# Attention of a hybrid mixer block: values ahead of the next unit's turning, result copy ahead of the scaling

**Profiler page.** How to read it: one execution, slowest core, us unless ns; L and a number is a source line. 1 busy time by engine, 2 the same in 40 slices (tenths; PEclk the granted TensorE clock), 3 DMA queues, 4 the chain that set the end, 5 groups by cost and what they waited for, 6 DMA issues and landing times.

```text
span 1480.4 us, 20446 instructions
## 1 busy us (share of the span) xinstructions
PE 1413.7 (95%) x7737; PEld 1156.2 (78%) x7737; DVE 724.8 (49%) x1022; ACT 550.1 (37%) x861; POOL 608.2 (41%) x291
## 2 busy tenths in 40 slices
PE   5989999999998999999999999999999999999997
PEld 1579667899986888778678888878877888887886
DVE  7664557893936887448875111133356121110122
ACT  4572543322315777634322222222222222223222
POOL 2362112160426553474344444444443444443442
PEclk9999999999999999999999999999999999999999
DMA  9762101414104545432323333333323433332332
GB/s 335 256 221 60 40 29 40 132 32 140 45 27 112 142 131 145 143 98 87 127 78 93 96 98 90 99 89 93 102 86 110 117 99 92 99 92 79 93 96 89
DMA packets 236447, 156.63 MB, mean 106 GB/s; under 512 B 10531, under 2 KB 221873, under 8 KB 236251
## 3 DMA queue, kind: packets, MB, share of 16 engines
q1 hardware_dynamic: 234387, 148.70, 33.2%
q10 hardware_dynamic: 1992, 6.99, 1.4%
HBM read 147.25 MB, written 8.81 MB: 105 GB/s over the span
## 4 chain that ended last, share of the span: by engine, by line
PE 81%; DVE 9%; SPq 3%; ACT 2%; DMA 2%; issue 2%; POOL 1%; DVEq 0%; ACTq 0%
PE ps L1909 33%; PE ps L1914 17%; PE ps L2070 11%; PE ps L2073 5%; PE ps L2230 2%; PE ps L2207 2%; PE ps L2168 2%; PE ps L2086 1%; SPq L527 1%; DMA rpad<-zpad 1%; PE ps L2115 1%; PE ps L2127 1%; DMA raw<-in_ktab 1%; PE ps L2210 1%; POOL hb_lo L1226 1%
## 5 line engine op out<-in xcount | busy, mean ns | idle before, releaser
L1127 POOL TENSOR_TENSOR w_lo<-raw,w_hi 128x1024 fp32r<-128x1024 f32 x152 | 371.4, 2443 | 473.1 <-ACT w_hi L704 473.1
L1909 PE MATMUL ps<-hb_hi,w_hi 128*128 128x512 f32 x768 | 303.8, 396 | 10.1 <-DVE g_t L1812 5.4
L1909 PE MATMUL ps<-hb_lo,w_hi 128*128 128x512 f32 x768 | 301.9, 393 | 0.0
L704 ACT ACTIVATE w_hi<-raw 128x1024 fp32r<-128x1024 f32 x152 | 160.1, 1053 | 178.5 <-PE ps L1914 171.6
L1914 PE MATMUL ps<-hb_hi,w_lo 128*128 128x512 f32 x768 | 194.0, 395 | 0.0
L1147 POOL TENSOR_TENSOR w_lo<-raw,w_hi 128x1024 fp32r<-128x1024 f32 x21 | 88.1, 4197 | 226.6 <-ACT w_hi L860 226.6
L1909 PEld LDWEIGHTS ps<-hb_hi,w_hi 128*128 128x128 f32 x768 | 145.7, 190 | 44.6 <-DVE hb_lo L1777 7.6
L1914 PEld LDWEIGHTS ps<-hb_hi,w_lo 128*128 128x128 f32 x768 | 145.9, 190 | 32.7 <-issue 2.5
L1909 PEld LDWEIGHTS ps<-hb_lo,w_hi 128*128 128x128 f32 x768 | 146.0, 190 | 29.8
L2070 PE MATMUL ps<-ha_hi,w_hi 128*128 128x512 f32 (+2 forms) x432 | 164.2, 380 | 3.7 <-ACT w_hi L860 3.4
L2070 PE MATMUL ps<-ha_lo,w_hi 128*128 128x512 f32 (+2 forms) x432 | 161.6, 374 | 0.0
(11 more groups left out here) (279 smaller groups left out, 2088.1 us busy)
## 6 DMA issues: line engine op xcount, KB each, us to landing
raw<-in_ffn_w_gu SPq DMA_DIRECT2D x88, 512.0 KB, 3.8
ada1x<-in_ada_w SPq DMA_DIRECT2D x32, 512.0 KB, 3.9
raw<-in_ffn_w_down SPq DMA_DIRECT2D x32, 512.0 KB, 4.1
raw<-in_w_in SPq DMA_DIRECT2D x22, 512.0 KB, 4.0
ada<-in_ada_w SPq DMA_DIRECT2D x4, 2048.0 KB, 21.9
raw<-in_w_out SPq DMA_DIRECT2D x16, 512.0 KB, 4.2
raw<-in_ffn_w_down SPq DMA_DIRECT2D x16, 384.0 KB, 3.5
raw<-in_ktab SPq DMA_DIRECT2D x8, 512.0 KB, 6.4
```

Of the source, the lines that this page charges most:

```text
L704: act.activation(w_hi[:, b, :], raw[:, b, :], ACT.Copy).then_inc(hi_done, 1)
L1127: pool.tensor_tensor(w_lo[:, b, :], raw[:, b, :], w_hi[:, b, :].bitcast(F32), ALU.subtract).then_inc(lo_done, 1)
L1909: pe.matmul(dst, w_hi[:, b, k * P:(k + 1) * P], x, start=start and i_ == 0 and n == 0, stop=False)
```

**Starting point.**

| what | value |
|---|---|
| time, median of 3 | 1478.46 us |
| profiled execution: its own time, its span | 1482.41 us, 1480.4 us |
| TensorE matmul busy in the span | 1413.7 us (95%) |
| VectorE, ScalarE, GpSimd busy in the span | 49%, 37%, 41% |
| 530 to 570 us (inside attention): TensorE, VectorE, ScalarE busy | 39.23, 33.03, 29.73 us of 40 |
| 530 to 570 us: granted TensorE clock | 1.00 |

**Computes.**

```python
def row_step(args):                      # one grid row of queries, 8 heads of 64
    q_r, r = args
    rs = jnp.clip(r - kr // 2, 0, rows - kr)
    k_blk = lax.dynamic_slice_in_dim(kg, rs, kr, axis=2)[:, :, :, kc]
    v_blk = lax.dynamic_slice_in_dim(vg, rs, kr, axis=2)[:, :, :, kc]
    s_loc = jnp.einsum('bhnqd,bhrnkd->bhnqrk', q_r, k_blk).astype(jnp.float32) * scale
    ...
    s_loc = jnp.where(valid, s_loc + bias[None].astype(jnp.float32), NEG_INF)
    s_ctx = jnp.einsum('bhnqd,bhcd->bhnqc', q_r, kcx).astype(jnp.float32) * scale
    s = jnp.concatenate([s_loc.reshape(B, H, n_cb, NA_COL_BLOCK, n_loc), s_ctx], axis=-1)
    p = jax.nn.softmax(s, axis=-1)
    ...
    return (jnp.einsum('bhnqrk,bhrnkd->bhnqd', p_loc, v_blk)
            + jnp.einsum('bhnqc,bhcd->bhnqd', p_ctx, vcx))
```

**Change tried.** On TensorE round n becomes `scores(n)`, `values(n-2)`, `turn(n-1)`. On VectorE the result copy of unit n-2 moves from behind the scaling of unit n to a place between the maxima and the scaling of unit n. No instruction is added or removed, and every wait keeps its semaphore and value. ScalarE's order is the same.

```diff
@@ VectorE, in the loop over n, behind the maxima @@
-                    for e in range(2):
-                        dve.wait_ge(exp_ok, 2 * n + e + 1)
-                        link(dve.reciprocal(arec[:, n % 2, e:e + 1], asum[:, n % 2, e:e + 1]))
-                        dve.tensor_scalar(pr[:, n % 2, e, 0:L + CTX], pr[:, n % 2, e, 0:L + CTX], arec[:, n % 2, e:e + 1], None, ALU.mult).then_inc(nrm_ok, 1)
                 if n >= 2:
                     hp, (rb, cb, _, _, _) = (n - 2) // 8, BLOCKS_Q[(n - 2) % 8]
                     dve.wait_ge(pv_done, n - 1)
                     dve.tensor_copy(p_q[:, hp, rb * HALF:(rb + 1) * HALF].rearrange("p (r b c) -> p b r c", b=4, c=16)[:, cb],
                                     ps[:, 7, 0:P].rearrange("p (r c) -> p r c", c=16)).then_inc(ot_free, 1)
+                if n < 32:
+                    for e in range(2):
+                        dve.wait_ge(exp_ok, 2 * n + e + 1)
+                        link(dve.reciprocal(arec[:, n % 2, e:e + 1], asum[:, n % 2, e:e + 1]))
+                        dve.tensor_scalar(pr[:, n % 2, e, 0:L + CTX], pr[:, n % 2, e, 0:L + CTX], arec[:, n % 2, e:e + 1], None, ALU.mult).then_inc(nrm_ok, 1)
@@ TensorE @@
             for n in range(34):
                 if 1 <= n < 32:
                     scores(n)
+                if n >= 2:
+                    values(n - 2)
                 if 1 <= n <= 32:
                     turn(n - 1)
-                if n >= 2:
-                    values(n - 2)
```

**Estimate beforehand.** TensorE bounds attention before; then a loop of values, turn and ScalarE's copies makes 31 rounds of 5.1 us, 23.6 us more, less about 3.5 us at the first values: about 20 us slower, 1498.5 us, range 1491 to 1505 us.

**Effect.** Change in run time: +1.7%.

The changed kernel took 1503.51 us (median of 4 runs, 1502.54 to 1505.62) against 1478.62 us for the kernel before beside it: ratio 1.0171, 95% interval 1.0158 to 1.0184, 24.9 us slower. The profiled execution took 1502.54 us with a span of 1500.4 us. Its span is only 20.0 us above that of the profile before, because that execution (1482.41 us) was itself 4 us above its median and began the first scores at 459.1 us, where this one began them at 455.0 us. So stretches are compared from the first scores on, not by the ends of the spans.

What follows compares the result with a forecast made beforehand.

Steps and rivals of the forecast that it cites:

- TensorE bounds attention before: Attention, old order: TensorE busy 39.23 of 40 us between 530 and 570 us; 31 rounds take 134.4 us, 4.34 us each.
- A loop of values, turn and copies that the scores do not cover: Attention rounds: values 1.46, turn 2.04, copies 1.50 us and two hand-overs of 0.05 us; scores cover only about 1.07 us.
- the next unit's exponentials would not hold the copies up: ScalarE in attention: the next unit's exponentials end before the turn does, so they should not delay the copies.
- The moved result copy on VectorE: VectorE in attention: the moved result copy finds the values nearly done and lies off the loop; no size given.
- A round of 5.1 us: Attention: each round takes 5.1 us against 4.34 us; 31 rounds are 158 us, 23.6 us more than 134.4 us.
- The first values gain 3.5 us: Start of attention: first values need only unit 0's copies, ending at 472.5 us, instead of starting at 476.1 us.
- The end as before: After attention: the output projection follows the last values in order, so about 20 us of loss reach the end.
- The way to the other side: Attention: copies start early enough to hide behind scores, values fill turn waits; end about 1470 us; faster by over 0.2%: 0.06.
- the 10.3 us in 15 waits: TensorE's transposes, old order: turns had waited 10.3 us in 15 waits for ScalarE, places that values could fill.

**Why the change made the kernel slower, and where the prediction was off.**

The change made the kernel 24.9 us slower (1503.51 against 1478.62 us, ratio 1.0171, 1.0158 to 1.0184), because it put ScalarE's copies of a turn on the critical path of every attention round. With values ahead of the next turn, only the scores (1.07 us) lie between a unit's turn and its values; the four copies (two of 128x512, one each of 128x128 and 128x256) take 1.53 us and start only at the turn's last transpose. A round became 5.20 us (values 1.56, turn 2.02, copies 1.53, two hand-overs 0.09) where it had been 4.34 us on average, 31 times. Two runs show it, against 1480.0 us for the kernel before beside them: with the same orders but values taken a further round later the kernel took 1480.86 us (ratio 1.0005), and with the same orders but the two large copies released a microsecond earlier 1484.09 us (1.0027).

Point by point:

- TensorE bounds attention before, at 4.34 us a round: held; the starts of the first values products of units 0 and 31 are 134.5 us apart in the trace before, 161.4 us after.
- A loop of values, turn and copies that the scores do not cover, with one wait in each round: held. The values waited for the copies 32 times, 21.7 us in all, and the chain of waits runs through ScalarE in every round. That the next unit's exponentials would not hold the copies up held too: ahead of the copies ScalarE waited for the turn's last transpose in 29 of 32 units, 45.4 us in all.
- The moved result copy on VectorE finds the values nearly done and is off the loop: the first half missed, as the copy waited for the values in 31 units, 30.4 us in all; the second half held. With VectorE's order put back and TensorE's kept, the kernel took 1506.14 us (1.0174), the same loss. Alone, with TensorE's old order, VectorE's half cost 0.7% (1489.99 against 1480.0 us), because there the scaling then waits for values that end just before the turn that needs it; that was not part of the forecast.
- A round of 5.1 us: the first mis-sized term. It measured 5.20 us, and 161.4 us over 31 rounds instead of 158.1 us, 3.3 us more. The values were taken at 1.46 us, as they ran behind transposes; behind the scores they take 1.56 us. The copies took 1.53 us instead of 1.50, why is not shown.
- The first values gain 3.5 us: too much. From the first scores to the first values product it was 17.0 us before and 14.5 us after, 2.5 us gained. The forecast had the values start with the end of unit 0's copies; a hand-over and the small product ahead of the values (L2225) take 0.36 us more. The copies themselves ended 14.2 us after the first scores and not 13.4 us; in unit 0's turn, behind waits, the granted clock fell to 0.50, and its eight transposes took 2.17 us instead of the 1.08 us of later turns.
- The end as before: missed a little. The last two rounds have no scores to run while the copies do, TensorE waited 1.62 us in each, and the last values and the first output projection products ran at a lower clock: 2.19 us from the last unit's values to the projection instead of 1.24 us, 0.95 us lost.

These three sum to 5.2 us, close to the 5.0 us between the forecast 1498.5 us and the measured 1503.5 us; all three err the same way, so nothing cancelled by luck. The range of 1491 to 1505 us held the time, 1.5 us below its upper end. The direction and the loop were right; the values' length was taken from another neighbourhood of instructions, and the lower clock at both ends of attention was left out. The way to the other side, waits at the turns given back with copies hidden behind the scores, did not happen: copies of 1.53 us are not hidden by scores of 1.07 us. There was also less to win than the 10.3 us in 15 waits that the prediction named: 6.4 us of them were waits of weight loads, and the products at the transposes waited 3.9 us in 4 waits. Even with the values' wait gone or nearly so, in the two runs above, the kernel came out no faster than before. Values behind scores cost TensorE 0.2 us more a round: a round of its own work is 4.60 us with values a round later, against 4.40 us in the old order. In the run with earlier copies, as an estimate, 30 rounds at 0.2 us are 6.0 us; TensorE's products waited 2.4 us less than before in the whole of attention, which leaves 3.6 us, and 4.1 us were measured. No run isolated this term.

**What to carry to other kernels.**

From this one kernel: when two steps of one unit swap places with a neighbour's, list for each pair "producer, copy, consumer" what now runs between them on the bound engine, and compare it with the copy's full length from the producer's last instruction. If it is shorter, the loop's length (all three pieces and the hand-overs) is the new period, however idle the copying engine looks. Give the consumer one more round of distance, or release the copy in parts, before reordering; and take a step's length from a place where it has the same neighbours as in the new order.

**What the runs showed of the hardware.**

TensorE's time depends on which kind of product follows which. In the kernel before, the weights of the small product ahead of the values (L2224) were loaded while the transposes before it still ran; the timeline of the weight loads before:

```profile
568.85 0.20 PEld L2215 LDWEIGHTS ps<-ident,pr 128*128 128x128 f32 x2 [0.20 <-issue]
569.02 0.30 PEld L2224 LDWEIGHTS ps<-selc,arow 128*128 128x128 f32 x2
```

The load starts at 569.02, the product at 569.13, and the values' first product 0.21 us after that:

```profile
569.34 1.32 PE L2230 MATMUL ps<-pT,vtm 96*64 96x128 f32 x20
```

In the run with values taken a round later the same product follows the scores, whose weights take 64 rows:

```profile
566.56 0.30 PEld L2169 LDWEIGHTS ps<-kh,ql 64*128 64x128 f32 x4
567.06 0.30 PEld L2225 LDWEIGHTS ps<-selc,arow 128*128 128x128 f32 x2 [0.19 <-issue]
```

Here the load waits 0.19 us with nothing to wait for in the profile, and starts with the product itself, at 567.06. Such a gap stands at four borders between groups in a round of the old order and at five in the new one (25 gaps, 4.3 us, at this line, none in the kernel before). The products of the same run show where the round grew:

```profile
567.06 0.38 PE L2225 MATMUL ps<-selc,arow 128*128 128x1 f32 x2
567.37 1.31 PE L2231 MATMUL ps<-pT,vtm 96*64 96x128 f32 x20
...
570.21 0.44 PE L2216 MATMUL ps<-ident,pr 128*128 128x128 f32 x2
570.58 0.56 PE L2169 MATMUL ps<-kh,qh 64*128 64x384 f32 x4
```

The small product now takes 0.31 us until the values start instead of 0.21 us, and the turn's last two transposes 0.37 us until the scores start (570.21 to 570.58), where they took 0.27 us until the small product before (568.86 to 569.13). Together that is the 0.2 us a round; that the one gap more causes it is argued from these rows and not tested. The Trainium skill (TensorE: Matmul & The Clock Gate, Step-by-step: what each phase is for) says that TensorE pulls weight loads ahead of running products when the row groups don't conflict or the background weight buffer is the target. The trace agrees in that the load ran ahead behind transposes, by 0.11 us, and shows that behind the 64-row scores it did not; why, these runs do not tell.

In the changed kernel the granted clock stayed at 1.00 from 480 to 620 us although TensorE waited 0.55 to 0.68 us in each round (busy 123.83 of 140 us). It fell at both ends of attention; two stretches (window, length, then busy us of TensorE, its weight loads, VectorE, ScalarE and GpSimd, each with its number of instructions, then the granted clock, the DMA share and GB/s):

```profile
464.00:467.00 3.00, 3.00 (x24) 2.00 (x24) 2.72 (x7) 1.22 (x3) 3.00 (x4) 0.50 0.00 0
...
630.00:634.00 4.00, 3.34 (x24) 2.90 (x25) 0.29 (x1) 1.02 (x4) 0.00 (x0) 0.65 0.44 131
```

The 0.50 is the lower of the two levels, 1.2 GHz; TensorE had been busy 1.17 us of the 4 us before it. The second fall came behind two waits of 1.62 us in consecutive rounds. The Trainium skill (TensorE: Matmul & The Clock Gate, Part 1: The HAM clock gate) names the two levels, 1.2 and 2.4 GHz, and the trace shows the first stretch at the one and the attention rounds at the other.
